# Two transformer blocks on one core: products with the un-normalised stream behind layer norms 0 to 2

### What does this kernel compute?

```python
for l in range(DEPTH):                       # DEPTH = 2
    sh1, sc1, g1, sh2, sc2, g2 = jnp.split(c_act @ w_ada[l] + b_ada[l], 6, axis=-1)
    h = modulate(x, sh1, sc1)                # x * (1 + scale) + shift
    y = short_conv_mixer(...) if l == 0 else forgetting_attention(...)
    x = layer_norm(ALPHA * x + g1 * y, ln1_g[l], ln1_b[l])     # norms 0 and 2
    h = modulate(x, sh2, sc2)
    y = (silu(h @ w_gate[l]) * (h @ w_up[l])) @ w_down[l]
    x = layer_norm(ALPHA * x + g2 * y, ln2_g[l], ln2_b[l])     # norms 1 and 3
x = second_block(x, ...)                     # not touched by the change
```

### What does the change do?

For norms 0 to 2, the first two chunks behind the norm multiply the shifted stream scaled by the column `a` (norm gain times modulation), without mean and inverse deviation. With `x' = x - shift`, mean `m` of `x'`, inverse deviation `r` and columns `a`, `b`, the wanted product is `W^T(a (x' - m) r + b) = r W^T(a x') - m r (W^T a) + W^T b`. `W^T a` and `W^T b` come from matmuls with four moving columns (`norm_columns`); VectorE puts the parts together when it takes a bank out. The normalised operands are still made, for the later chunks, and overwrite the raw ones tile by tile when the second chunk has used them. The sums of the tiles for norms 0 to 2 are one part over all eight tiles (GpSimd adds tiles 6 and 7 as well), and the shift is read from its PSUM bank by VectorE instead of being copied by ScalarE first, here in norm 3 too. The two extra weight cuts `cut(...)` are placed by hand.

```diff
+        NORM_FIRST = tuple((where[a][0], where[b][n]) for a, b, n in (("ffn0_gate0", "ffn0_up0", 0), ("fox_q", "fox_q", 1),
+                                                                      ("ffn1_gate0", "ffn1_up0", 0)))
...
+            def norm_columns(n, x):                      # TensorE
+                i = NORM_FIRST[n][x]
+                wh, wl = w_tile(i, False), w_tile(i, True)
+                for b in range(2):
+                    c, c0 = slice(b * P, (b + 1) * P), 16 + 8 * x + 4 * b
...
+                    for k in range(DT):
+                        e.matmul(B[7][:, c0:c0 + 4], wh[:, k, c], norm_w[:, k, :], start=k == 0, stop=False, skip_group_check=True)
+                        ins = e.matmul(B[7][:, c0:c0 + 2], wl[:, k, c], norm_w[:, k, 0:2], start=False, stop=k == DT - 1, skip_group_check=True)
+                ins.then_inc(*mark(sums_full, "norm_columns", n, x))
+
+            def norm_products(n):
+                i, u = NORM_FIRST[n]
+                raw, raw_lo = (lambda k: ("raw", n, k)), (lambda k: ("raw_lo", n, k))
+                take(i)
+                norm_columns(n, 0)
+                product(i, H_hi, H_lo, raw, raw_lo, stop=False, order=range(DT - 1))
+                ln_sums(n)
+                product(i, H_hi, H_lo, raw, raw_lo, start=False, order=[DT - 1])
+                take(u)
+                norm_columns(n, 1)
+                ln_spread(n)
+                product(u, H_hi, H_lo, raw, raw_lo, tiles_of=n)
...
             def ln_gather(n, d):                         # ScalarE
...
                     square(dst, X[i], ("sq", n, i), ("shifted", n, i), sq_free(n, i))
+                    if n < 3:
+                        for s in due(seen, ("shifted", n, i), ("ln_cols", n), ("used", LAST_USE[n])):
+                            e.wait_ge(*s)
+                        e.activation(H_hi[i], X[i], ACT.Identity, scale=col_at(n, 0)[:, i:i + 1]).then_inc(*mark(act_operand, "raw", n, i))
...
+            def ln_operand(n, gates=None):               # ScalarE
                 ln_root(n)
...
+                cut(NORM_FIRST[n][1] + 1)
+                for s in due(seen, ("spread", "ln", n)):
+                    e.wait_ge(*s)
+                e.activation(inv_dev, B[4][:, :], ACT.Copy).then_inc(*mark(act_moved, "dev_moved", n))
+                for d in range(DT):
+                    operand_hi(("h", "ln", n), d, col_at(n, 0), col_at(n, 1), ("normed", n, d), ("ln_cols", n), ("tile_used", n, d))
+                    if d == 2 and gates is not None:
+                        for b in range(2):
+                            for s in due(seen, ("gate_in", gates, b)):
+                                e.wait_ge(*s)
+                            e.activation(gate_ring[b], gate_ring[b], ACT.Silu, bias=norm_b(0, b)).then_inc(*mark(act_curve, "gate", gates, b))
...
             def ln_gather(n, d):                         # VectorE
...
-                    e.tensor_tensor(X[i], X[i], x_shift, ALU.subtract).then_inc(*mark(dve_stream, "shifted", n, i))
+                    e.scalar_tensor_tensor(out=X[i], in0=B[4][:, :], scalar=-D / (2.0 * P), in1=X[i], op0=ALU.mult, op1=ALU.add).then_inc(
+                        *mark(dve_stream, "shifted", n, i))
...
+                for i in range(0 if d == 3 else d - 1, d + 1) if d >= 3 and d % 2 and n < 3 else ():
+                    for s in due(seen, ("raw", n, i), ("used", LAST_USE[n])):
+                        e.wait_ge(*s)
+                    e.scalar_tensor_tensor(out=H_lo[i], in0=X[i], scalar=col_at(n, 0)[:, i:i + 1], in1=H_hi[i].bitcast(F32), op0=ALU.mult,
+                                           op1=ALU.subtract).then_inc(*mark(dve_operand, "raw_lo", n, i))
...
+            def norm_out(n, x, b, dst, event):           # VectorE, for each of the four banks
+                pos = place_of[NORM_FIRST[n][x]] + b
+                for s in due(seen, ("full", pos), ("dev_moved", n), ("ln_sums", n)):
+                    e.wait_ge(*s)
+                e.tensor_tensor(dst, bank_at(pos)[:, :], inv_dev, ALU.mult).then_inc(*mark(dve_bank, "emptied", pos))
+                for s in due(seen, ("emptied", pos), ("mean_dev", n), ("norm_sum", n, x)):
+                    e.wait_ge(*s)
+                e.scalar_tensor_tensor(out=dst, in0=mean_dev, scalar=norm_a(x, b), in1=dst, op0=ALU.mult, op1=ALU.add).then_inc(
+                    *mark(dve_stream, *event))
...
             def normalise(n):                            # VectorE
...
                 centre(1)
                 centre(2)
+                if n < 3:
+                    cut(NORM_FIRST[n][1] + 1)
...
+                    e.scalar_tensor_tensor(out=mean_dev, in0=B[6][:, :], scalar=-1.0, in1=inv_dev, op0=ALU.mult, op1=ALU.mult).then_inc(
+                        *mark(dve_stream, "mean_dev", n))
                 for d in range(DT):
...
                     if d > 0 and n < 3:
-                        operand_lo(("hlo", "ln", n), d - 1, ("ln", n))
+                        operand_lo(("hlo", "ln", n), d - 1, ("ln", n), ln_full, ("tile_used", n, d - 1))
+                    if d == 2 and n < 3:
+                        if n == 1:
+                            norm_queries(n, 0)
+                        else:
+                            norm_gates(n, f"ffn{n // 2}")
                 if n < 3:
-                    operand_lo(("hlo", "ln", n), DT - 1, ("ln", n))
+                    operand_lo(("hlo", "ln", n), DT - 1, ("ln", n), ln_full, ("tile_used", n, DT - 1))
+                    if n == 1:
+                        norm_queries(n, 1)
+                    else:
+                        norm_ups(n, f"ffn{n // 2}")
```

More of the change, by code:

```diff
@@ L369, in program @@
         LN_NAME = ("ln1_g", "ln1_b", 0), ("ln2_g", "ln2_b", 0), ("ln1_g", "ln1_b", DT), ("ln2_g", "ln2_b", DT)
+        summed = lambda n: DT if n < 3 else SUMMED
         LN_STREAM = (("conv_out", 1), ("ffn0_down1", 2), ("fox_o", 1), ("ffn1_down1", 2))
+        NORM_FIRST = tuple((where[a][0], where[b][n]) for a, b, n in (("ffn0_gate0", "ffn0_up0", 0), ("fox_q", "fox_q", 1),
+                                                                      ("ffn1_gate0", "ffn1_up0", 0)))
+        LAST_USE = (where["conv_b"][-1], where["ffn0_up1"][-1], where["fox_v"][-1])
+        inv_dev, mean_dev, ln_full = G[10], G[11], G[21:24]
+        norm_raw, norm_sum = stat[:, 216:232], stat[:, 232:240]
+        norm_a = lambda x, b: norm_sum[:, 4 * x + 2 * b:4 * x + 2 * b + 1]
+        norm_b = lambda x, b: norm_sum[:, 4 * x + 2 * b + 1:4 * x + 2 * b + 2]
         LN_SEGS = ((("w_ada", 0, 4), ("w_ada", 0, 3)), (("w_ada", 1, 1), ("w_ada", 1, 0)),
@@ L656, in take, with product @@
                     mod_sum(g // 4 - 1)
-            def product(i, hi, lo, hi_of, lo_of, start=True, stop=True, order=None, before=()):
+            def product(i, hi, lo, hi_of, lo_of, start=True, stop=True, order=None, before=(), tiles_of=None):
                 _, kt, n, _ = plan[i]
@@ L680, in product @@
                             ins.then_inc(*mark(bank_full, "half", i))
+                        elif tiles_of is not None and b == n // P - 1:
+                            ins.then_inc(*mark(tile_used, "tile_used", tiles_of, k))
+                if tiles_of is not None:
+                    marks.table[("tile_used", tiles_of, DT - 1)] = marks.table[("full", pos + n // P - 1)]
                 if stop:
@@ L713, in ln_mean @@
             def ln_mean(n):
-                for s in due(seen, ("ln_pair", n), ("normed", n - 1, DT - 1) if n in (1, 3) else None):
+                for s in due(seen, ("ln_pair", n), ("normed", n - 1, DT - 1) if n in (1, 3) else None, ("dev_moved", n - 1) if n else None):
                     e.wait_ge(*s)
@@ L718, in ln_sums @@
             def ln_sums(n):
-                parts = ((x_total, x_squares, ("total", n, 5), ("sq_added", n, 5)),
-                         (X[6], sq_ring[1], ("shifted", n, 6), ("sq", n, 6)), (X[7], sq_ring[0], ("shifted", n, 7), ("sq", n, 7)))
+                parts = [(x_total, x_squares, ("total", n, summed(n) - 1), ("sq_added", n, summed(n) - 1))]
+                parts += [(X[d], sq_ring[(d - 1) % 2], ("shifted", n, d), ("sq", n, d)) for d in range(summed(n), DT)]
                 for i, (x, x2, x_ready, x2_ready) in enumerate(parts):
-                    last = i == 2
+                    last = i == len(parts) - 1
                     for s in due(seen, x_ready, (("vecs",), ("centred", 0, DT - 1), ("fox_o_lo", FOX_PAIRS - 1), ("centred", 2, DT - 1))[n]):
@@ L730, in ln_sums, with ln_spread @@
                 ins.then_inc(*mark(sums_full, "ln_sums", n))
-                for s in due(seen, ("diag", "ln", n), ("shift", n)):
+            def ln_spread(n):
+                for s in due(seen, ("diag", "ln", n), ("shifted", n, DT - 1)):
                     e.wait_ge(*s)
                 spread(B[4], diag).then_inc(*mark(sums_full, "spread", "ln", n))
+            def norm_columns(n, x):
[3 more added lines that the diff above has]
```

(106 more changed lines are left out.)

34 lines of the change are left out of this document (18 added, 16 removed).

### What does the profiler show before the change?

One profiled execution on the slowest core, in us unless ns is written; L12 is line 12 of the kernel. 1 busy time (PEld: TensorE's weight loads), 2 busy tenths in 40 slices (PEclk: granted clock), 3 DMA queues, 4 the chain that ended last, 5 costly groups with the idle time before them and its releaser, 6 DMA issues.

```text
span 2178.6 us, 23981 instructions
## 1 busy us (share of the span) xinstructions
PE 2040.4 (94%) x9877; PEld 1672.7 (77%) x9877; DVE 986.0 (45%) x1324; ACT 684.7 (31%) x911; POOL 340.4 (16%) x271
## 2 busy tenths in 40 slices
PE   4999899999988999989999998999967899999988
PEld 3888788888866777768888877977756788888877
DVE  5656744554453455452232245444466422322343
ACT  2222322122223444332212232445432332222242
POOL 2302420000032210330100032001011211001120
PEclk8999899999989999999999996999978999999999
DMA  8554355655422221123233231420202132232230
GB/s 323 193 193 154 102 208 179 207 194 186 131 89 84 84 93 59 59 77 98 73 110 108 69 95 40 137 84 24 68 0 78 39 126 87 87 116 90 73 109 39
DMA packets 186095, 237.59 MB, mean 109 GB/s; under 512 B 8680, under 2 KB 167154, under 8 KB 185730
## 3 DMA queue, kind: packets, MB, share of 16 engines
q1 hardware_dynamic: 184240, 234.94, 32.7%
q10 hardware_dynamic: 1746, 1.11, 0.2%
HBM read 231.80 MB, written 4.24 MB: 108 GB/s over the span
## 4 chain that ended last, share of the span: by engine, by line
PE 87%; DVE 6%; issue 3%; ACT 2%; POOL 1%; DMA 1%; ACTq 0%; DVEq 0%; POOLq 0%
PE bank L676 22%; PE bank L673 22%; PE bank L670 22%; PE bank L703 2%; DVE w_lo L1676 1%; PE bank L649 1%; PE bank L812 1%; ACT w_hi L1221 1%; PE bank L1050 1%; PE bank L850 1%; PE bank L1054 1%; PE bank L1053 1%; PE bank L874 1%; PE bank L1021 1%; PE bank L838 1%
## 5 line engine op out<-in xcount | busy, mean ns | idle before, releaser
L1676 DVE TENSOR_TENSOR w_lo<-w_raw,w_hi 128x2048 fp32r<-128x2048 f32 (+2 forms) x170 | 369.1, 2172 | 555.6 <-ACT w_hi L1221 536.1
L670 PE MATMUL bank<-operand_hi,w_hi 128*128 128x512 f32 x1464 | 578.4, 395 | 13.8 <-issue 7.8
L673 PE MATMUL bank<-operand_hi,w_lo 128*128 128x512 f32 x1464 | 576.3, 394 | 5.6 <-DVE w_lo L1676 5.6
L676 PE MATMUL bank<-operand_lo,w_hi 128*128 128x512 f32 x1464 | 576.6, 394 | 2.8 <-DVE operand_lo L1746 2.3
L1221 ACT ACTIVATE w_hi<-w_raw 128x2048 fp32r<-128x2048 f32 (+2 forms) x170 | 297.2, 1749 | 276.3 <-PE bank L676 167.3
L670 PEld LDWEIGHTS bank<-operand_hi,w_hi 128*128 128x128 f32 x1464 | 278.8, 190 | 73.2 <-issue 13.7
L676 PEld LDWEIGHTS bank<-operand_lo,w_hi 128*128 128x128 f32 x1464 | 278.3, 190 | 66.7 <-DVE operand_lo L1746 6.3
L673 PEld LDWEIGHTS bank<-operand_hi,w_lo 128*128 128x128 f32 x1464 | 278.9, 191 | 65.2 <-DVE w_lo L1676 7.3
L673 PE MATMUL bank<-hidden_hi,w_lo 128*128 128x512 f32 x664 | 259.7, 391 | 6.6 <-DVE w_lo L1676 6.5
L670 PE MATMUL bank<-hidden_hi,w_hi 128*128 128x512 f32 x664 | 261.5, 394 | 1.6 <-ACT w_hi L1221 1.6
L676 PE MATMUL bank<-hidden_lo,w_hi 128*128 128x512 f32 x640 | 249.8, 390 | 0.0
(11 more groups left out here) (340 smaller groups left out, 2295.5 us busy)
## 6 DMA issues: line engine op xcount, KB each, us to landing
mod_raw<-in_w_ada_dram SPq DMA_DIRECT2D x42, 1024.0 KB, 5.5
w_raw<-in_ffn_w_gate_dram SPq DMA_DIRECT2D x22, 1024.0 KB, 5.4
w_raw<-in_ffn_w_up_dram SPq DMA_DIRECT2D x22, 1024.0 KB, 5.3
w_raw<-in_conv_w_in_dram SPq DMA_DIRECT2D x12, 1024.0 KB, 5.2
w_raw<-in_ffn_w_down_dram SPq DMA_DIRECT2D x16, 768.0 KB, 4.5
w_raw<-in_w_in_dram SPq DMA_DIRECT2D x12, 1024.0 KB, 5.4
w_raw<-in_w_gate_dram SPq DMA_DIRECT2D x11, 1024.0 KB, 5.3
w_raw<-in_w_up_dram SPq DMA_DIRECT2D x11, 1024.0 KB, 5.3
```

Source lines behind the costliest of these rows:

```text
L670: e.matmul(bank, wh[:, k, c], hi[k], start=first, stop=False)
L673: e.matmul(bank, wl[:, k, c], hi[k], start=False, stop=False)
L676: ins = e.matmul(bank, wh[:, k, c], lo[k], start=False, stop=stop and last)
L1676: e.tensor_tensor(w_lo[i % 2][:, 0:n], w_raw[i % 3][:, 0:n], w_hi[i % 2][:, 0:n].bitcast(F32), ALU.subtract).then_inc(*mark(lo_cut, "lo", i))
```

### How long did it take before?

| what | value |
|---|---|
| time, median of 3 runs | 2177.89 us (2175.91 to 2178.22) |
| the profiled execution's own time | 2180.36 us |
| its span | 2178.6 us |
| granted TensorE clock, mean of the span | 0.958 |
| busy: TensorE matmul, VectorE, ScalarE, GpSimd | 2040.4, 986.0, 684.7, 340.4 us |
| share of the chain that ended last: TensorE, VectorE, issue, ScalarE | 87%, 6%, 3%, 2% |

### What did the forecast say?

The prediction took TensorE's waits at three norms as what the end waits for: a 10 us lead less 5 to 9 us given back leaves about 3 us each, 9 us in all, so 2169 us, from 2150 to 2185.

### Did it help?

Change in run time: +0.75%.

The changed kernel takes 2194.43 us (median of 4 runs, 2192.81 to 2198.35) against 2177.02 us of the kernel before beside it: a ratio of 1.0075, 95% interval 1.006 to 1.009. It is slower by about 17 us, and outside the range that was given.

The account below looks back on a forecast made before the run.

Parts of the forecast that it names:

- a lead of 10 us by the end of the third chunk: Norm 1: third chunk ends about 45 us behind the residual, at 680 instead of 690, 10 us ahead.
- 5 to 9 us given back at the fourth chunk's weight cut: Each norm: cut stands behind the two banks' work on VectorE and ScalarE, another 4.5 us, and takes 2.2 us.
- 3 x 6.7 us: TensorE's added weight sums, each norm: two sets of 32 at 0.105 us each, 6.7 us.
- its terms, 21, 16 and 4.5 us: Third chunk's delay: spread about 21 us after the residual, eight VectorE tiles 16 us, taking two banks out 4.5 us more.
- the forecast price of the sums: On TensorE at each norm: weight sums cost 0.105 us each, 6.7 us for two sets of 32.
- the 22 us lost at norm 1 in the kernel before: Norm 1, residual's last product to second chunk's start: 33.0 us less one chunk's 10.6 us, 22 us lost.
- I take norms 0 and 2 to be alike: Norm 1's gain of about 3 us was taken for norms 0 and 2 too, 9 us in all.
- The rival of the forecast: VectorE's longer queue holds the fourth chunk 14 us instead of 7 in each norm, about 2190 us; slower 0.21.

### Why the forecast of a faster kernel was wrong

The forecast was a sum for each of the three norms: a lead of 10 us by the end of the third chunk, less 5 to 9 us given back at the fourth chunk's weight cut, so about 3 us kept, 9 us in all. Three steps failed. The lead was 6.5 us; norm 0, taken to be like norm 1, gave back 14.0 us; and the residuals ahead of the norms, put at nothing, lost 8.8 us.

**Main cause.** The changed kernel is slower because the work that it adds to VectorE stands, in program order, ahead of the weight cuts and modulation steps that TensorE's next chunks need. VectorE is 45 to 48% busy over the whole span, but between a norm's spread and the fourth chunk it has hardly a pause (31.85 of 34 us at norm 0). Moving only work on VectorE (and the matching weight cut on ScalarE), with every operation kept, took the kernel from a ratio of 1.0075 to 0.9979 of the kernel before, about 21 us: a weight cut in the residual before norm 1 ahead of the raw operands' low parts, the fourth chunk's cut ahead of the second chunk's banks at each norm, and two modulation steps of norm 0 into idle time. The first alone gave 1.003, the first two 1.0011. The fourth chunk's cut is near the noise by itself, but gave 3.4, 3.8 and 4.7 us in three comparisons. Leaving out seven eighths of the weight sums brings as much as the three moves (2174.0 us, ratio 0.9978), but that work had been counted, at 3 x 6.7 us.

**The lead was over-sized: 6.5 us a norm, not 10.** The forecast had the third chunk end 45 us behind the residual, held by VectorE's tiles (its terms, 21, 16 and 4.5 us, make 41.5; nothing is named for the rest, and the 21 holds a spread of 1 us where its row has 2.09). It starts 39.2 us behind at norm 1, where about 34 would have been needed, and TensorE did not wait for VectorE until then: it was busy for 39.20 of 39.20 us. What failed is that its work was counted at the full clock. The granted clock was 0.83 there, so about 39.2 x 0.17 / 0.5 = 13 us ran at the lower level, 1.2 GHz of 2.4, which is near 6.5 us lost. With the same sums in place, and only the cut in the residual moved, the granted clock in this stage was 1.00 and the third chunk started 32.8 us behind, 6.4 us earlier. At that clock the forecast price of the sums holds: with 4 in a set instead of 32, the rest left out of the result, it started at 27.3 us, 5.5 us earlier for 56 sums, where the forecast has 5.9. A bigger lead is not kept as a whole, however: with the clock at 1.00 the fourth chunk waited 5.5 us for its cut instead of 3.9.

**The stage before was read amiss in one place.** Of the 22 us lost at norm 1 in the kernel before, all were put down to sums, the spread and VectorE's tiles, up to a start of the second chunk at 668.07. That is its second matmul; the first starts at 665.68, and both come late for cut weights:

```profile
665.68 0.50 PE L670 MATMUL bank<-operand_hi,w_hi 128*128 128x512 f32 x1 [1.99 <-ACT w_hi L1221]
668.07 0.79 PE L673 MATMUL bank<-operand_hi,w_lo 128*128 128x512 f32 x1 [1.89 <-DVE w_lo L1676]
```

So 3.9 us of the 22 were waits for a cut. In the changed kernel waits of the same size, 1.96 and 1.91 us, stand at the fourth chunk of this norm.

**What is given back was under-sized at norm 0, and at the range's end at norm 2.** The forecast named the right wait, the fourth chunk's weight cut behind the second chunk's banks on VectorE and ScalarE, at 5 to 9 us in each norm, and took norms 0 and 2 to be like norm 1. By the fifth chunk 14.0, 6.0 and 9.0 us are given back. Norm 1, from whose rows it was worked out, is in the range. (In the run that moved only the residual's cut, norm 0 does the same work; its lead there was 1.5 us and 12.1 us were given back.) At norm 0 two modulation steps stand in the same queue, and the cut moved ahead only passed the wait on: the fifth chunk's modulation sum then waited 5.7 us, and the kernel gained 4 us in all. The step "I take norms 0 and 2 to be alike" left the modulations out; with them in idle time, beside both cuts ahead, the fifth chunk at norm 0 starts 75.8 us behind the residual instead of 79.9, but still not at the 73.3 us of the kernel before. At norm 2, where no such steps follow, the cut moved ahead brought the fifth chunk under the 64.1 us of before: with both cuts ahead it starts at 59.8 instead of 66.7 us, from the same start of the third chunk, 36.0 us. The rival of the forecast, 14 us at each norm and 2190 us, holds at norm 0 alone; that it came nearer in time is luck, since the smaller lead and the residuals make up the rest.

**The residuals were not looked at.** The forecast began at the last residual matmul. In the residuals ahead of norms 0 and 1, VectorE now makes four low parts in a row; TensorE waited 5.1 us for the cut behind them before norm 1 and 2.0 us before norm 0, and 8.8 us are lost in the residuals in all, half of the difference. With that cut alone ahead before norm 1, the kernel took 2185.3 us instead of 2194.4.

**The sum, by the trace.** Leads of 6.4 to 6.6 us, less 14.0, 6.0 and 9.0, make +9.6 us at the norms; +8.8 us in the residuals; -1.7 us at the start. That is +16.7 us by the fifth chunk behind norm 2. From there to the end the changed kernel took 1182.7 us and the kernel before 1186.6, so the two profiled spans differ by 12.8 us, and the medians by 17.4. Most of these 3.9 us arise in the second block, which the change does not touch; why is not shown.

**Left open.** Putting the norm's sums and spread earlier on TensorE brought nothing (ratio 1.0067), but VectorE's last low operand was then ready at most 2.2 us earlier, so it does not tell how much an earlier end of its queue would bring. What decides how long the lower clock lasts at a norm is open too: with all the sums in TensorE's order of the changed kernel, ten stretches from the residual to the third chunk at norms 1 and 2 (five kernels) had granted clocks of 0.83 to 1.00; with an eighth of them all four had 1.00.

### What carries over to other kernels?

When a change moves work off the critical engine, write down for each other engine what stands in its queue, in program order, between the work you add and the next thing the critical engine needs from it. A share of 45% over the span says nothing about the 30 us behind a norm. Do it for every place the change touches, also for the stage ahead of it, and do not carry one stage's account over to another whose queue holds other work. And when a reorder brings little, look for the next wait of the same queue before dropping the cause: here one order gave 4 us, and three together 21.

### What did the runs show of the hardware?

VectorE's new low parts (two operands from SBUF) took 1.70 us each, 6.78 us for four, while GpSimd's additions ran beside them (1.71 to 1.75 us each, 1.29 to 1.30 without), and 0.94 us each once they came later. The weight cut that took their place beside GpSimd took 2.37 us, where the next one of its size took 1.48. The Trainium skill, in "SBUF — State Buffer", section "SBUF: two separate sides", says that the two engines share a port pair which one of them holds for a whole instruction, for VectorE operations with two SBUF inputs among others. The trace agrees in that the durations fit turns taken one by one, 1.70 beside 1.71 us; such a turn is shorter than the shortest of both operations together, 0.75 and 1.29 us.

TensorE's clock fell although its rows show it busy all the time: in the 39.2 us behind the residual at norm 1 it was busy for 39.20 and was granted 0.83 on average, and the fall came while it ran matmuls of two and four columns, 0.11 us apart before and 0.21 us after:

```profile
651.59 0.25 PE L765 MATMUL bank<-norm_weights,w_lo 128*128 128x2 f32 x1
651.70 0.25 PE L764 MATMUL bank<-norm_weights,w_hi 128*128 128x4 f32 x1
651.81 0.31 PE L765 MATMUL bank<-norm_weights,w_lo 128*128 128x2 f32 x1
651.98 0.35 PE L764 MATMUL bank<-norm_weights,w_hi 128*128 128x4 f32 x1
652.19 0.35 PE L765 MATMUL bank<-norm_weights,w_lo 128*128 128x2 f32 x1
```

With an eighth of these it stayed at 1.00. But the narrow matmuls alone do not make it fall: with all of them, the clock stayed at 1.00 at norm 1 of the run with the residual's cut moved alone (32.77 us) and at norm 2 of the run with the fourth chunk's cut ahead (32.77 us), where the changed kernel had 0.91 and 35.98 us for the same work.
